# Order of the convolutions, a copy buffer for the samples, table loads, and the place of the samples' last stages in a two-layer decoder trunk

## The edit

It changes the following. (1) The steps of the even layer: the convolutions, but for the first of unit 0, come one item or so earlier than before, the followers start five steps behind the leader instead of four, and the samples have a list of their own. (2) The samples' shifted rows go to a fourth Z buffer, which only they use; the three others are 544 columns wide instead of 608, the GLU ring has five rows instead of six, and `wcvs` and `gl32` share memory with other tiles. (3) A table set is loaded only when the one that is loaded is another, at the first function that needs it; one LOGEXP load stands at the very start and one ahead of the last square. (4) In phase 1 the samples run the output projection and the gates of the odd layer in the leader's list, beside unit 2; the end of the list holds unit 3 alone, and its result is stored in quarters. (5) The state rows of the samples are doubled on ScalarE in four parts, and their load comes earlier. (6) The second and third weight pieces are issued when the last quarter of unit 0's input has landed; before, the second was issued at once and the third with the others after unit 1's input. (7) The reloads of the inputs of units 2 and 3 come in halves, and the last scalings and stores of units 0 and 1 at other steps.

```diff
 def even_steps(t):
+    tail = [[("cg", t, 2), ("ya", t, 1), ("lnx", t, 0)], [("ax", t, 2), ("lnx", t, 1), ("yb", t, 0)], [("bg", t, 2), ("lnx", t, 2), ("yb", t, 1)],
+            [("az", t, 2), ("lnx", t, 3), ("yb", t, 2)], [("cg", t, 3), ("ya", t, 2), ("yb", t, 3)], [("ax", t, 3)], [("bg", t, 3)], [("az", t, 3), ("ya", t, 3)]]
     if t == S:
-        steps = [[item for item in step if not item[0].startswith(("ln", "yb"))] for step in even_steps(0)]
-        steps = [[(item[0], S, item[2]) for item in step] for step in steps]
-        for i, items in ((27, [("lnsum", S)]), (28, [("lnvar", S), ("lnroot", S)]), (29, [("lnx", S, 0), ("lnx", S, 1), ("yb", S, 0)]),
-                         (30, [("yb", S, 1), ("lnx", S, 2), ("lnx", S, 3), ("yb", S, 2)]), (31, [("yb", S, 3)])):
-            steps[i] += items
-        return steps
-    return [[("v", t, 0)], [("g", t, 0), ("shift", t, 0)], [("z", t, 0)], [("v", t, 1)], [("g", t, 1), ("shift", t, 1)], [("z", t, 1)],
-            [("conv", t, 0)], [("v", t, 2), ("cast", t, 0)], [("g", t, 2), ("shift", t, 2)], [("z", t, 2)],
-            [("conv", t, 1)], [("v", t, 3), ("cast", t, 1)], [("g", t, 3), ("shift", t, 3)], [("z", t, 3)],
-            [("conv", t, 2)], [("cg", t, 0), ("cast", t, 2)], [("ax", t, 0)], [("bg", t, 0)], [("conv", t, 3)], [("az", t, 0), ("cast", t, 3)],
-            [("cg", t, 1), ("ya", t, 0)], [("ax", t, 1), ("lnsum", t)], [("bg", t, 1), ("lnvar", t)], [("az", t, 1), ("lnroot", t)],
-            [("cg", t, 2), ("ya", t, 1), ("lnx", t, 0)], [("ax", t, 2), ("lnx", t, 1), ("yb", t, 0)], [("bg", t, 2), ("lnx", t, 2), ("yb", t, 1)],
-            [("az", t, 2), ("lnx", t, 3), ("yb", t, 2)], [("cg", t, 3), ("ya", t, 2), ("yb", t, 3)], [("ax", t, 3)], [("bg", t, 3)], [("az", t, 3), ("ya", t, 3)]]
+        return [[("v", t, 0)], [("g", t, 0), ("shift", t, 0)], [("z", t, 0)], [("v", t, 1)], [("g", t, 1), ("shift", t, 1)], [("conv", t, 0)],
+                [("z", t, 1), ("cast", t, 0)], [("v", t, 2)], [("g", t, 2), ("shift", t, 2)], [("conv", t, 1)], [("z", t, 2), ("cast", t, 1)],
+                [("v", t, 3)], [("g", t, 3), ("shift", t, 3)], [("conv", t, 2)], [("z", t, 3), ("cast", t, 2)], [("cg", t, 0)], [("conv", t, 3)],
+                [("ax", t, 0)], [("bg", t, 0)], [("az", t, 0), ("cast", t, 3)], [("cg", t, 1), ("ya", t, 0)], [("ax", t, 1)], [("bg", t, 1)], [("az", t, 1)],
+                [("cg", t, 2), ("ya", t, 1)], [("ax", t, 2)], [("bg", t, 2)], [("az", t, 2), ("lnsum", t)], [("cg", t, 3), ("ya", t, 2), ("lnvar", t), ("lnroot", t)],
+                [("ax", t, 3), ("lnx", t, 0), ("lnx", t, 1), ("yb", t, 0)], [("bg", t, 3), ("yb", t, 1), ("lnx", t, 2), ("lnx", t, 3), ("yb", t, 2)],
+                [("az", t, 3), ("ya", t, 3), ("yb", t, 3)]]
+    first = [[("conv", t, 0)], [("z", t, 1), ("cast", t, 0)]]
+    if t == 0:
+        first = [[("z", t, 1)], [("conv", t, 0), ("cast", t, 0)]]
+    return [[("v", t, 0)], [("g", t, 0), ("shift", t, 0)], [("z", t, 0)], [("v", t, 1)], [("g", t, 1), ("shift", t, 1)]] + first + [
+            [("v", t, 2)], [("g", t, 2), ("shift", t, 2)], [("conv", t, 1)], [("z", t, 2), ("cast", t, 1)],
+            [("v", t, 3)], [("g", t, 3), ("shift", t, 3)], [("conv", t, 2)], [("z", t, 3), ("cast", t, 2)],
+            [("cg", t, 0)], [("ax", t, 0)], [("conv", t, 3)], [("bg", t, 0), ("cast", t, 3)], [("az", t, 0)],
+            [("cg", t, 1), ("ya", t, 0)], [("ax", t, 1), ("lnsum", t)], [("bg", t, 1), ("lnvar", t)], [("az", t, 1), ("lnroot", t)]] + tail
...
-def spread(kind, t, n, steps, per=2):
-    return [(s, [(kind, t, n, k) for k in range(i * per, i * per + per)]) for i, s in enumerate(steps)]
+def spread(kind, t, n, steps, per=2, start=0):
+    return [(s, [(kind, t, n, start + k) for k in range(i * per, i * per + per)]) for i, s in enumerate(steps)]
...
 def order():
-    o = [("square", 0, 0, k) for k in range(8)] + sums(0, 0, range(8)) + [("root", ((0, 0),))]
+    o = [("table",)] + [("square", 0, 0, k) for k in range(8)] + sums(0, 0, range(8)) + [("root", ((0, 0),))]
     o += [("scale", 0, 0, k) for k in range(8)]
     for ph in range(2):
         a, b = 2 * ph, 2 * ph + 1
-        lead, more = [a], [b] + [S] * ph
-        both = lambda steps: [sum((x[i] for x in steps), []) for i in range(len(steps[0]))]
+        more = [b] + [S] * ph
         if ph == 0:
-            extra = spread("square", 1, 0, range(0, 2), 4) + [(2, sums(1, 0, range(8)) + [("root", ((1, 0),))])] + spread("scale", 1, 0, [3], 8) + [(8, [("inputs",)])]
+            extra = spread("square", 1, 0, range(1, 3), 4) + [(3, sums(1, 0, range(8)) + [("root", ((1, 0),))])] + spread("scale", 1, 0, [4], 8) + [(8, [("inputs",)])]
         else:
-            extra = ([(i, [("scale", 3, 0, 2 * i + 2), ("scale", 3, 0, 2 * i + 3)]) for i in range(3)] + [(0, [("square", 1, 2, 7)]), (2, sums(1, 2, range(4, 8)) + [("root", ((1, 2),))])]
-                     + spread("scale", 0, 2, (3, 5, 7, 9)) + [(6, [("store", 0, 0)]), (10, [("store", 0, 1)]), (16, [("again", 2)])]
-                     + spread("scale", 1, 2, (11, 13, 15, 17)) + [(14, [("store", 1, 0)]), (18, [("store", 1, 1)]), (24, [("again", 3)])])
-        o += staggered(both([even_steps(u) for u in lead]), [even_steps(u) for u in more], 4, extra)
-        o += staggered([[("out", u, 0, k) for u in lead] for k in range(8)], [[[("out", u, 0, k)] for k in range(8)] for u in more], 8)
-        o += gates(lead, more, 0, [e for u in lead for e in spread("scale", u, 1, (11, 12, 13, 14))])
+            extra = ([(i, [("scale", 3, 0, 2 * i), ("scale", 3, 0, 2 * i + 1)]) for i in range(4)] + [(0, [("square", 1, 2, 7)]), (2, sums(1, 2, range(4, 8)) + [("root", ((1, 2),))])]
+                     + [(0, [("store", 0, 0)])] + spread("scale", 0, 2, (4, 5, 6, 7), 1, 4) + [(8, [("store", 0, 1)]), (16, [("again", 2, 0)]), (20, [("again", 2, 1)])]
+                     + spread("scale", 1, 2, (9, 11, 13, 15)) + [(12, [("store", 1, 0)]), (17, [("store", 1, 1)]), (24, [("again", 3, 0)]), (28, [("again", 3, 1)])])
+        o += staggered(even_steps(a), [even_steps(u) for u in more], 5, extra)
+        o += staggered([[("out", a, 0, k)] for k in range(8)], [[[("out", u, 0, k)] for k in range(8)] for u in more], 8,
+                       [(2 * j, [("twice", j)]) for j in range(4)] if ph == 0 else ())
+        o += gates([a], more, 0, spread("scale", a, 1, (11, 12, 13, 14)))
         extra = ([(0, [("square", u, 1, 7) for u in more]), (2, sums(b, 1, range(4, 8)) + (sums(S, 1, range(8)) if S in more else []) + [("root", tuple((u, 1) for u in more))])]
                  + [e for u in more for e in spread("scale", u, 1, (3, 4, 5, 6))])
-        o += staggered(both([odd_steps(u) for u in lead]), [odd_steps(u) for u in more], 7, extra)
+        o += staggered(odd_steps(a), [odd_steps(u) for u in more], 7, extra)
+        lead, more = [a] + [S] * ph, [b]
...
-        o += staggered([[("out", u, 1, k) for u in lead] for k in range(8)], [[[("out", u, 1, k)] for k in range(8)] for u in more], 8, extra)
+        o += staggered([[("out", u, 1, k) for u in lead] for k in range(8)], [[[("out", b, 1, k)] for k in range(8)]], 8, extra)
         if ph == 0:
             o += gates(lead, more, 1, [(0, [("early", 3)])] + spread("scale", S, 0, (1, 2, 3, 4)) + spread("square", 3, 0, (10, 11), 4)
-                       + [(12, sums(3, 0, range(8)) + [("root", ((3, 0),))]), (15, [("scale", 3, 0, 0), ("scale", 3, 0, 1)])])
+                       + [(12, sums(3, 0, range(8)) + [("root", ((3, 0),))])] + spread("scale", 0, 2, (12, 13, 14, 15), 1))
         else:
-            o += gates(lead, more, 1, [e for u in lead for e in spread("scale", u, 2, (11, 12, 13, 14))] + [(13, [("store", a, 0)]), (15, [("store", a, 1)])]
-                       + [(15, [("store", S, 0)]) for u in lead if u == S])
-    o += [("square", u, 2, 7) for u in more] + sums(3, 2, range(4, 8)) + (sums(S, 2, range(8)) if S in more else []) + [("root", tuple((u, 2) for u in more))]
+            o += gates(lead, more, 1, [e for u in lead for e in spread("scale", u, 2, (11, 12, 13, 14))] + [(13, [("store", a, 0)]), (15, [("store", a, 1), ("store", S, 0)])])
+    o += [("table",), ("square", 3, 2, 7)] + sums(3, 2, range(4, 8)) + [("root", ((3, 2),))]
     for k in range(8):
-        o += [("scale", 3, 2, k)] + ([("store", 3, k // 4)] if k % 4 == 3 else [])
-    if S in more:
-        o += [("scale", S, 2, k) for k in range(8)] + [("store", S, 0)]
+        o += [("scale", 3, 2, k)] + ([("last", k // 2)] if k % 2 else [])
     return o
...
-    glu = [sb(f"glu{i}", [128, 544], BF16) for i in range(6)]; glu_last = sb("glu_last", [128, 4, 30], BF16); glu_s = sb("glu_s", [128, 4, 612], BF16)
-    Z = [sb(f"Z{i}", [128, 4, 608], BF16) for i in range(3)]
+    glu = [sb(f"glu{i}", [128, 544], BF16) for i in range(5)]; glu_last = sb("glu_last", [128, 4, 30], BF16); glu_s = sb("glu_s", [128, 4, 612], BF16)
+    Z = [sb(f"Z{i}", [128, 4, 544 if i < 3 else 608], BF16) for i in range(4)]
```

(102 more changed lines are left out.)

## The program it belongs to

```python
def _trunk(x, p, buf_a, buf_b, buf_pool, start_pos, ...):      # float32 throughout
    h = x
    for i in range(2):
        hn = _rmsnorm(h, norm_g[i])
        if i % 2 == 0:
            proj = einsum('btd,de->bte', hn, w_in_even)        # 1024 -> 7 * 512
            a_bg, a_cg, a_x, a_z, b_val, b_gate, b_z = _split(proj, EVEN_SPLITS)
            conv_a, nb_a = _causal_dwconv(buf_a, a_cg * a_x, conv_a_w)       # width 3
            y_a = a_bg * conv_a * silu(a_z)
            glu = b_val * sigmoid(b_gate)
            conv_b, nb_b = _causal_dwconv(buf_b, glu, conv_b_w)              # width 31
            conv_b = conv_b + conv_b_bias
            y_b = silu(_layernorm(conv_b, ln_b_gamma, ln_b_beta)) * silu(b_z)
            out = einsum('bte,ed->btd', concatenate([y_a, y_b], -1), w_out_even)
        else:
            u, z = _split(einsum('btd,de->bte', hn, w_in_odd), (1024, 1024))
            # trailing means over 2, 4, 8, 16 rows minus the token, mapped per group of 256
            y_c, nb_p = _causal_multiscale_pool(buf_pool, u, start_pos, pool_map, pool_scale)
            out = einsum('bte,ed->btd', y_c * silu(z), w_out_odd)
        h = h + out
        pe = einsum('btk,kd->btd', p[i], ple_proj[i])          # 256 -> 1024
        h = h + pe * sigmoid(einsum('btd,de->bte', h, ple_gate[i]))
    y = _rmsnorm(h, final_norm_g)
    return y, new_a, new_b, new_pool        # new buffers: the last 2, 30 and 15 rows

# prompt: x (8, 2048, 1024), buffers of zeros; samples: x (128, 8, 1024), buffers given.
# _trunk runs once on each, with the same weights; all outputs of both are returned.
```

## Baseline

| | before |
|---|---|
| time, median of 3 runs | 784.82 us (783.91 to 786.5) |
| profiled execution: its own time, span | 784.74 us, 783.2 us |
| spans of the eight cores | 773.9 to 783.2 us |
| busy: TensorE, VectorE, ScalarE, GpSimd | 695.5, 440.6, 328.4, 63.1 us |
| share of the chain that ended last: TensorE, VectorE, issue, DMA, ScalarE | 61%, 13%, 9%, 8%, 4% |
| copies into Z, prompt units and samples, issue to landing (median) | 7.0 and 10.0 us |
| TensorE in 0 to 20 us: busy, granted clock | 3.02 us, 1.00 |
| busy share of the DMA engines in 420 to 450 us | 1.00 |
| last matmul ends, span ends | 769.8 us, 783.2 us |

### Its profile

The page is one execution under the profiler, slowest core; times in us unless marked ns, Lnnn a source line. Parts: engine busy times, 40 slices in busy tenths (PEclk is TensorE's granted clock), DMA queues, the critical chain, the costliest instruction groups (busy, mean ns, idle before and its releaser), DMA issues.

```text
span 783.2 us, 14342 instructions; the slowest of 8 cores (773.9 to 783.2 us)
## 1 busy us (share of the span) xinstructions
PE 695.5 (89%) x4080; PEld 325.8 (42%) x4080; DVE 440.6 (56%) x833; ACT 328.4 (42%) x585; POOL 63.1 (8%) x99
## 2 busy tenths in 40 slices
PE   1769999899988978999999859898999899999991
PEld 0224444344433433443444435444545345545450
DVE  0331346774576675384743416887467748853675
ACT  2612334444544312567633315435356523223463
POOL 2300000101010031000100000000101000000000
PEclk9989999999999999999999979999999999999996
DMA  8796943526272438474699973534514435641014
GB/s 204 145 218 121 195 84 54 84 53 108 38 112 45 82 54 163 90 179 68 114 177 226 255 181 69 147 60 87 95 28 81 72 76 105 118 83 29 1 55 191
DMA packets 32122, 85.06 MB, mean 109 GB/s; under 512 B 4768, under 2 KB 17568, under 8 KB 30368
## 3 DMA queue, kind: packets, MB, share of 16 engines
q0 software_dynamic: 13392, 45.85, 36.1%
q1 hardware_dynamic: 17792, 29.90, 13.8%
q10 hardware_dynamic: 864, 8.39, 3.0%
HBM read 107.50 MB, written 11.86 MB: 152 GB/s over the span
## 4 chain that ended last, share of the span: by engine, by line
PE 61%; DVE 13%; issue 9%; DMA 8%; ACT 4%; SPq 2%; DVEq 1%; ACTq 0%
PE bank L346 17%; PE bank L411 13%; PE bank L420 13%; PE bank L436 5%; DMA Z<-glu 4%; PE bank L426 3%; PE bank L371 3%; PE bank L355 3%; DMA Z<-glu_s 2%; DMA h<-xp 2%; DVE dt L772 2%; PE bank L399 2%; SPq L863 2%; DVE rows L624 2%; PE bank L448 1%
## 5 line engine op out<-in xcount | busy, mean ns | idle before, releaser
L346 PE MATMUL bank<-rows,wring 128*128 128x512 bf16 (+1 forms) x1280 | 251.3, 354 | 6.4 <-DVE dt L683 2.9
L346 PEld LDWEIGHTS bank<-rows,wring 128*128 128x128 bf16 x1280 | 115.3, 99 | 135.1 <-issue 22.4
L420 PE MATMUL bank<-rows,wring 128*128 128x512 bf16 (+1 forms) x640 | 130.4, 347 | 0.0
L411 PE MATMUL bank<-rows,wring 128*128 128x512 bf16 (+1 forms) x640 | 121.1, 350 | 3.1 <-DVE dt L683 2.6
L813 POOL DMA_DIRECT2D wring<-wts x82 | 43.6, 534 | 577.4 <-PE bank L346 327.4
L411 PEld LDWEIGHTS bank<-rows,wring 128*128 128x128 bf16 x640 | 57.3, 98 | 65.4 <-issue 8.0
L420 PEld LDWEIGHTS bank<-rows,wring 128*128 128x128 bf16 x640 | 57.8, 98 | 61.4
L724 DVE TENSOR_TENSOR h<-bank,h 128x512 f32<-128x512 f32 x80 | 46.6, 607 | 61.5 <-PE bank L411 57.2
L730 DVE SCALAR_TENSOR_TENSOR at<-at,bank 128x512 f32<-128x512 f32 x80 | 48.3, 604 | 46.5 <-ACT at L563 46.5
L558 ACT ACTIVATE rows<-h 128x512 bf16<-128x512 f32 x80 | 43.1, 562 | 74.3 <-DVE h L724 74.2
L436 PE MATMUL bank<-rows,wring 128*128 128x512 bf16 (+1 forms) x320 | 66.0, 352 | 9.1 <-DVE rows L624 9.1
(11 more groups left out here) (92 smaller groups left out, 556.5 us busy)
## 6 DMA issues: line engine op xcount, KB each, us to landing
wring<-wts POOLq DMA_DIRECT2D x82, 512.0 KB, 6.0
Z<-glu SPq DMA_DIRECT2D x64, 135.0 KB, 7.0
wide<-xp SPq DMA_DIRECT2D x2, 2048.0 KB, 11.8
y_p<-h ACTq DMA_DIRECT2D x4, 1024.0 KB, 8.0
h<-xp ACTq DMA_DIRECT2D x2, 2048.0 KB, 11.4
y_p<-h SPq DMA_DIRECT2D x4, 1024.0 KB, 4.1
Z<-glu_s SPq DMA_DIRECT2D x16, 151.5 KB, 10.0
h<-xp SPq DMA_DIRECT2D x4, 512.0 KB, 14.4
```

The source lines that it names most:

```text
L346: mm = pe.matmul(b[:, 0:T(t)], lhsT=wt(t, chunk, k), rhs=src[:, k, 0:T(t)], start=(k == 0), stop=(k == 7))
L411: mm = pe.matmul(b[:, 0:T(t)], lhsT=wt(t, chunk, k), rhs=yc(t)[:, k, 0:T(t)], start=(k == 0), stop=(k == 7))
L420: mm = pe.matmul(b[:, 0:T(t)], lhsT=wt(t, (f"gate{l}", oc), k), rhs=hb(t)[:, k, 0:T(t)], start=(k == 0), stop=(k == 7))
```

## Measured

The edit hardly moved the run time (+0.38%).

| | before | after |
|---|---|---|
| time, median | 785.07 us (20 runs) | 787.97 us (20 runs) |
| ratio to before | | 1.0038 (95% interval 1.0019 to 1.0056) |
| profiled execution: its own time, span | 784.74 us, 783.2 us | 790.19 us, 788.6 us |
| span, mean over cores and runs | 780.1 us | 780.6 us |
| slowest less fastest core, mean of runs | 7.0 us | 12.5 us |

The kernel became 0.4% slower; 769 us had been forecast. The mean core lost only 0.5 us; the slowest core, which is the time, lies farther from the mean (5.7 us against 3.3). The means over cores come from 29 runs before and 19 after.

What follows compares the result with a forecast made beforehand. TensorE was taken to set the time, busy 695.5 of 783.2 us, so its idle time and low-clock stretches counted. Gains of 4 + 9 + 4 less 1 made 16 us, so 769 us, range 757 to 781.

Steps and rivals of the forecast that it cites:

- Start: Start of the kernel: holding the second weight piece back brings first rows some 3 us earlier; 4 us gained in all.
- The price put on the clock: At the start, after the first waits: clock at 0.66 for ten microseconds, about 3 us of lost work.
- Samples' buffer: Second half, samples' last convolution: their own copy buffer ends queueing behind prompt units; 7 us of wait, 2 of clock.
- The clock's 2 us: Second half, 450 to 475 us at clock 0.80: 2 us of about 5 us of clock regained.
- End: End of the kernel: table load off the path (1), samples' scalings gone (1.8), last store halved (about 1); 4 us.
- the samples' eight scalings leave it: End of the kernel: of sixteen scalings taking 7.49 us, the samples' eight leave the path; 1.8 us gained.
- Table loads and doubling: Cost of table loads following the first Tanh or Silu's wait after a root, and samples' rows doubled on ScalarE; 1 us.
- The strongest way to slower: All four sample copies slow with one buffer: 24 us of TensorE waits against 10, near 790 us; slower given 0.08.

## Review

### Why the prediction was wrong

**Main cause.** The change put the followers five steps behind the leader instead of four and moved a load of 0.6 MB for the samples to the first convolution of unit 1. In phase 0 this makes the copy of a GLU row of unit 1 follow directly behind three loads for the samples on the same queue, with the moved load running beside them. That copy took 19.6 us on the slowest core, no copy in the stretch more than 9.8 us before, and its convolution waited 7.3 us; over the cores the waits for copies at 60 to 115 us rose from 0.0 to 5.5 us. With those four loads issued later, and the convolutions as close as the change put them, the kernel took 776.8 us instead of 788.0 (ratio to before 0.9901, 0.9870 to 0.9932), and the waits of that stretch were gone on all cores. With the distance between copy and convolution put back in phase 0 alone (order of the steps and lag of four) and the loads where the change has them, two runs gave 772.4 and 774.5 us. Either cure is enough for these waits, so it is the meeting of the two that costs some 10 us.

The close order and the lag of five alone in the kernel before cost 2 us (ratio 1.0026). The copy stood directly behind the three loads there too, but it took 14.6 us at most and the waits were 0.9 us a core. The moved load was not beside it, and the weight pieces and the buffers were those of before; which of these makes the difference, no run shows.

The Trainium skill, page "DMA: Bandwidth & Descriptors", section "Queues, rings and completion order", says that each DMA engine works off the descriptors of one queue in their order, and takes turns between queues. The trace fits this: on the slowest core the three loads landed 13.4 to 17.5 us after their issue at 65.7 to 67.0 us, the last at 84.5 us, and the copy issued behind them at 90.5 us; with the loads gone no copy took more than 9.6 us on any core. How much the load on the other queue adds was not separated.

**A second loss, in phase 1.** The collision is not all that the change lost. With only the order of the steps within units 0 to 3 put back (lag of five and loads as changed) the kernel took 780.0 us, although the waits at 60 to 115 us stayed at 4.6 us a core. On the mean core 1.4 us came back by the output projection of phase 0, and 6.0 us between it and the last LayerNorm sum of phase 1 (345.8 us against 351.8), where the wait at the first convolution of unit 2 fell from 7.0 to 3.3 us. With a lag of four besides, that stretch took 352.8 us, so it is short only with the old order and the lag of five together. This split rests on one profiled execution of each. No run had both the late loads and the old order, so whether their gains add up is open.

**Why the slowest core suffers more is open.** The mean core went from 780.1 to 780.6 us, but the distance between fastest and slowest from 7.0 to 12.5 us. In the execution of the changed kernel that was profiled the new wait in phase 0 is 2.9 us on one core and 7.8 on another, and with the loads late the spread was 7.6 us, which speaks for the collision. But the spread was 11.5 us with the close order and the lag of five alone in the kernel before, where the waits of that stretch were 0.9 us a core, and 10.4 us in four runs with order and lag put back. So the collision is at most a part of it.

Point by point:

- **Start, 4 us forecast.** Right as far as it went: the first projection starts 3.6 us earlier (21.1 against 24.7 us), and so does the first convolution. That this is the weight piece held back fits, though no run changed it alone; with the close order and the lag of five alone the first projection started at 25.0 us. Its wait fell from 4.3 to 0.6 us a core. The lead was gone by the output projection of phase 0. The price put on the clock was too high: at 0.66 in ten microseconds of which TensorE was busy 6.64 it is 2.3 us of work and not 3, and it was not won back (30 to 60 us run at 0.84 on the mean core, before 0.93).
- **Samples' buffer, 9 us forecast (7 of wait, 2 of clock).** The wait fell from 8.2 to 2.5 us a core, but the buffer is not the whole reason: the close order and the lag of five alone, without the buffer, lowered it to 5.3 us, and with both put back and the buffer kept it was 4.6 us. There the buffer, with the samples' new list, took 3.6 us of the 7; no run changed the buffer alone. The clock's 2 us came: 450 to 475 us run at 0.98 on the mean core, before at 0.86 (the 5 us that the forecast read there count idle time too; on the 16.81 us that TensorE was busy it is 3.4). But the forecast did not look at what the shorter distance does to the prompt units. A new wait of 7.0 us appeared at the first convolution of unit 2, where with a lag of five only unit 2's own projections lie between a row and its use. The two nearly cancel.
- **End, 4 us forecast.** The step that failed is "the samples' eight scalings leave it". From unit 3's last VectorE product (`h<-at,h`) to the end of the span the mean core took 13.1 us, before 16.3, so the path behind that product did shorten. But the product itself came later: 7.4 us after unit 3's last embedding matmul began, before 4.8. The samples' scalings had moved into the four steps in which unit 2's last scalings already stood, and VectorE paces those steps: 3.3 us each, where TensorE needs 2.2 (before, 3.5 on both). From that matmul to the end it is 20.5 us against 21.1. With the samples put back beside unit 3 it is 20.5 us too, and the kernel took 788.0 us. The whole end gained 0.6 us, and the samples' new place nothing.
- **Table loads and doubling, 1 us forecast.** With the loads put back behind each root the mean core took 777.3 us against 780.6, so the term may be 3 us; the intervals of the two kernels' times touch, and it stays open. The change saved only two of 35 loads. The Trainium skill, page "ScalarE: Activation LUTs", section "What ACT_TABLE_LOAD costs", gives a load about 1,283 ns and a drain of about as much again. The trace agrees on the load (1.28 us) and not on the drain: in the kernel before a load begins at 768.62 us, 0.02 us after the activation ahead of it, and the next activation begins at 769.91 us, 0.01 us after the load.
- **The strongest way to slower** named the right mechanism in the wrong place. It had the samples' copies late under full load; they became faster (6.2 us against 10.0). The prompt units' copies became late.

The step that failed above all is the sum itself: it priced the waits that the change removes, and gave no term to the shorter distance of all prompt copies nor to the samples' loads that now stand ahead of and beside one of them. That measured some 10 us. The old trace held both numbers: copies of 7 us in the median and up to 9.8 us in that stretch, and DMA engines 0.95 and 0.99 busy from 70 to 90 us.

The accounts close. At the first convolution the changed kernel leads by 3.6 us; by the output projection of phase 0 it has lost 6.3; from there to the last LayerNorm sum of phase 1 it wins 5.4; behind that it loses 2.5. The mean core ends even, and the slowest 2.9 us later.

### What to carry to other kernels

Before work is moved closer to the transfer that feeds it, list what else is issued on the transfer's queue in the same step; a copy of 135 KB behind 1.5 MB waits for it, and one step of lag decides whether it is behind. A wait that a change removes is only half of the sum: price the waits that it shortens the cover of. On eight cores look at the mean and at the slowest: here the mean core moved by 0.5 us and the slowest, which is the time, by 2.9.

### What the runs showed of the hardware

With the samples' loads moved away, a copy of 135 KB through SyncE's queue landed within 9.6 us on every core at 55 to 100 us; behind those loads the longest copy took 17.3 us on the mean core and 19.6 us at most. The granted clock fell at such waits: it was 0.50, 1.2 GHz, from 90 to 94 us on the slowest core, right behind a wait of 7.3 us. TensorE's 32 convolution matmuls took 3.60 us there and 3.25 us behind the wait of 8.1 us at unit 2, and 1.91 us at full clock, which is a cost of 1.3 to 1.7 us on top of the wait.
